# Sample latent attention with eight page slots, late value weights and another order of maximum and transposes

### Which function is being tuned?

```python
ckv_past = cache_ckv[l, page_table].reshape(Bd, past, KV_LORA)     # past 8192, KV_LORA 256
kr_past = cache_krope[l, page_table].reshape(Bd, past, QK_ROPE)    # QK_ROPE 32
...
s_past = jnp.einsum('bthc,bkc->bhtk', q_lat, ckv_past) + jnp.einsum('bthr,bkr->bhtk', q_rope, krope_past)
p, _ = masked_softmax_stats(jnp.concatenate([s_past, s_new], axis=-1) * MLA_SCALE, mask)
o_lat = einsum('bhtk,bkc->bthc', p, ckv)
...
o_a = jnp.einsum('bshc,chd->bshd', o_lat, w_uv).reshape(B, S, MIX_A)
```

### What was edited?

Eight page slots stand in place of seven; the room is found by loading the value weights late, into the place of the queries, and by placing a zeroed buffer in the host buffer. The two transfers of a page share one semaphore. On VectorE, the maximum of item 0 comes ahead of the transposes for item 1; in the other items it comes behind all six transposes of the next item. On ScalarE the shrink factor is made behind the exponentials, and the exponentials of the second window part go ahead of those of the item. TensorE's order is the same but for the merges near the end; the value product can be called in parts.

```diff
-    AHEAD = 7
+    AHEAD = 8
-    w_v = b.sb("w_v", [P, H_A * 2, VH])
+    w_v = [sample.q_rot[:], sample.q_lat[:].rearrange("p r s q -> p (r s) q")[:, 0:H_A, :]]
-    more = b.sb("more", [P, 2, M, KVL])
+    more = b.sb("more", [P, 3, M, KVL])
-    q_side = b.sb("q_side", [P, 2, DEC_B, Q])
+    q_side = host.buf[:, SEQ:SEQ + 2 * DEC_B * Q].rearrange("p (c s q) -> p c s q", c=2, q=Q)
-    slots = [more[:, 1, :, :], late.slots[4]] + late.slots[0:4] + [more[:, 0, :, :]]
+    slots = [more[:, 2, :, :], late.slots[4]] + late.slots[0:4] + [more[:, 0, :, :], more[:, 1, :, :]]
...
             if i == OUT_AT:
                 sp.wait_ge(scores_done, NPAIR)
+                for k in range(2):
+                    sp.dma_start(w_v[k], io["w_uv"][:, k * P:(k + 1) * P, :].rearrange("h p n -> p h n")).then_inc(consts, 16)
                 for k in range(4):
                     output.load_out(sp, k)
...
-        for l in range(EARLY, AHEAD):
+        for l in range(EARLY, AHEAD + 2):
             load_page(l)
         pool.memset(ways, 1.0).then_inc(ways_set, 1)
         pool.memset(ways_mask[:], 0.0).then_inc(ways_set, 1)
-        pool.memset(q_side[:], 0.0).then_inc(q_zero, 1)
+        pool.wait_ge(k_turned, 3 * EARLY)
+        pool.memset(q_side, 0.0).then_inc(q_zero, 1)
...
         for n in range(NPAIR):
             s = rider_before(n)
+            score(n, 0, CB + 1)
             if n == NPAIR - 1:
                 merges(0)
-            score(n)
             if s is not None:
                 turn_rows_probs(n, s, 0)
                 score_rows(s, 1)
+            elif n:
+                value(n - 1, 0, 3)
+            if s is not None:
                 value_rows(n, s, 0)
                 turn_rows_probs(n, s, 1)
             elif n:
-                if n == NPAIR - 1:
-                    merges(1)
-                value(n - 1)
+                value(n - 1, 3, M)
...
         def exponentials(n):
             s, g = divmod(n, PER_SAMPLE)
             act.wait_ge(biased, n + 1)
-            act.activation(shrink[:, n:n + 1], nb[:, s, g:g + 1], ACT.Exp, bias=nb[:, s, g + 1:g + 2], scale=-1.0)
             if n:
                 act.wait_ge(p_done, n)
...
+            act.activation(shrink[:, n:n + 1], nb[:, s, g:g + 1], ACT.Exp, bias=nb[:, s, g + 1:g + 2], scale=-1.0).then_inc(shrunk, 1)
...
             if s is not None:
                 exponentials_of_rows(s, 0)
                 keep_rows_probs(s, 0)
+                exponentials_of_rows(s, 1)
...
             exponentials(n)
             if s is not None:
-                exponentials_of_rows(s, 1)
                 keep_rows_probs(s, 1)
...
             if s is not None:
                 maxima_of_rows(s, 0)
+            if n == 0:
+                maxima(n)
             if ahead:
                 for k in range(3):
                     turn_keys(2 * n + 2, k)
-                if s is None:
-                    turn_keys(2 * n + 3, 0)
-            else:
-                keep_merged(0)
-            maxima(n)
-            if not ahead:
-                keep_merged(1)
-            if s is not None:
                 turn_keys(2 * n + 3, 0)
-                maxima_of_rows(s, 1)
-            if ahead:
+                if s is not None:
+                    maxima_of_rows(s, 1)
                 turn_keys(2 * n + 3, 1)
                 turn_keys(2 * n + 3, 2)
+            else:
+                for at in range(0, 4):
+                    combine(at)
+                keep_merged(0)
+            if n == LEFT + 1:
+                window_falls()
+            if n:
+                maxima(n)
```

More of the change, by code:

```diff
@@ L1953, in sample_attention @@
     ident2 = b.sb("ident2", [P, Q])
-    w_v = b.sb("w_v", [P, H_A * 2, VH])
+    w_v = [sample.q_rot[:], sample.q_lat[:].rearrange("p r s q -> p (r s) q")[:, 0:H_A, :]]
     shared = b.sb("shared", [P, DEC_B, Q])
     latT = b.sb("latT", [P, 2, H_A, NS])
+    pT = b.sb("pT", [P, 2, M, Q])
     keysT = b.sb("keysT", [P, 2, M, KVL])
     turned = [late.turned, keysT[:]]
-    more = b.sb("more", [P, 2, M, KVL])
+    acc_win = b.sb("acc_win", [P, 2, DEC_B, KVL + 2])
     gmax, gmax_win = b.sb("gmax", [P, 2]), b.sb("gmax_win", [P, 2])
@@ L1966, in sample_attention @@
     fall, z = (b.sb(n, [P, 2, DEC_B]) for n in ("fall", "z"))
-    acc_win = b.sb("acc_win", [P, 2, DEC_B, KVL + 2])
-    kr = b.sb("kr", [P, AHEAD, M * ROPE])
-    krT = b.sb("krT", [P, 2, 2, M * ROPE])
+    more = b.sb("more", [P, 3, M, KVL])
     qbT, kbT, qcT = (b.sb(n, [P, 2, NS]) for n in ("qbT", "kbT", "qcT"))
@@ L1975, in sample_attention @@
     k_rows = b.sb("k_rows", [P, WIN_TILES + REST_TILES, KVL])
+    v_rows = b.sb("v_rows", [P, WIN_TILES + REST_TILES, KVL])
     mem_kT = b.sb("mem_kT", [P, 2, NMEM])
@@ L1978, in sample_attention @@
     v_new = b.sb("v_new", [DEC_T, KVL])
+    restT = b.sb("restT", [P, 2, REST_TILES * P])
+    winT = b.sb("winT", [P, 2, GK])
+    kr = b.sb("kr", [P, AHEAD, M * ROPE])
+    krT = b.sb("krT", [P, 2, 2, M * ROPE])
     pT_win = b.sb("pT_win", [P, 2, HALF, P])
-    restT = b.sb("restT", [P, 2, REST_TILES * P])
     probs_win = b.sb("probs_win", [P, HALF, P])
-    winT = b.sb("winT", [P, 2, GK])
     probs = b.sb("probs", [P, M, P])
-    v_rows = b.sb("v_rows", [P, WIN_TILES + REST_TILES, KVL])
-    pT = b.sb("pT", [P, 2, M, Q])
-    q_side = b.sb("q_side", [P, 2, DEC_B, Q])
     ways_mask = b.sb("ways_mask", [P, WAYS])
+    q_side = host.buf[:, SEQ:SEQ + 2 * DEC_B * Q].rearrange("p (c s q) -> p c s q", c=2, q=Q)
     ways = winT[:].rearrange("p c n -> p (c n)")[:, 0:WAYS]
@@ L2001, in sample_attention @@
     consts = b.sem("consts")
-    ckv_loaded = [b.sem(f"ckv_loaded{i}") for i in range(AHEAD)]
-    kr_loaded = [b.sem(f"kr_loaded{i}") for i in range(AHEAD)]
+    page_loaded = [b.sem(f"page_loaded{i}") for i in range(AHEAD)]
     q_loaded = sample.q_loaded
-    k_turned, scores_done, max_done, biased, exp_done, p_done, pT_kept, pv_done, acc_done = (
-        b.sem(n) for n in ("k_turned", "scores_done", "max_done", "biased", "exp_done", "p_done", "pT_kept", "pv_done", "acc_done"))
+    k_turned, scores_done, max_done, biased, exp_done, shrunk, p_done, pT_kept, pv_done, acc_done = (
+        b.sem(n) for n in ("k_turned", "scores_done", "max_done", "biased", "exp_done", "shrunk", "p_done", "pT_kept", "pv_done", "acc_done"))
     win_turned, win_kept_act, win_kept_dve, win_scored, win_max, win_biased, win_exp_done, win_p_done, win_pT_kept, win_valued, win_acc = (
@@ L2016, in sample_attention @@
         b.sem(n) for n in ("win_moved", "win_link", "win_exp", "win_act", "mem_scaled", "win_dve", "win_stored"))
-    CONSTS, EARLY = 5, host.EARLY
+    CONSTS, EARLY = 4, host.EARLY
     def page_at(l):
@@ L2022, in page_at @@
         return pages_ahead[:, l - 1, :].rearrange("p (m c) -> p m c", c=KVL) if l < EARLY else slots[l % AHEAD]
-    loads_of = lambda l: 16 * (l // AHEAD + (1 if l % AHEAD >= EARLY else 0))
+    loads_of = lambda l: 32 * (l // AHEAD + (1 if l % AHEAD >= EARLY else 0))
     PAST_LINKS, WIN_LINKS = 9, 13
@@ L2060, in sync @@
             sp.dma_start(dst[0:W, 512:], io[name][:, 1024:]).then_inc(ways_loaded, 16)
-        sp.dma_start(w_v[:], io["w_uv"].rearrange("h (k p) n -> p (h k) n", p=P)).then_inc(consts, 16)
         for h in range(2):
@@ L2112, in load_page @@
             rows = bass.IndirectOffsetOnAxis(ap=rows_of[:, l:l + 1], axis=0)
-            pool.indirect_dma_start(kr[:, u, :], None, kr_rows, rows).then_inc(kr_loaded[u], 16)
+            pool.indirect_dma_start(kr[:, u, :], None, kr_rows, rows).then_inc(page_loaded[u], 16)
             if l >= AHEAD + EARLY:
@@ L2117, in load_page @@
                 pool.wait_ge(pv_done, 1)
-            pool.indirect_dma_start(slots[u].rearrange("p m c -> p (m c)"), None, ckv_rows, rows).then_inc(ckv_loaded[u], 16)
-        for l in range(EARLY, AHEAD):
+            pool.indirect_dma_start(slots[u].rearrange("p m c -> p (m c)"), None, ckv_rows, rows).then_inc(page_loaded[u], 16)
+        for l in range(EARLY, AHEAD + 2):
             load_page(l)
@@ L2127, in gpsimd @@
         pool.memset(ways_mask[Q:, WAYS - DEC_T:], NEG).then_inc(ways_set, 1)
-        for l in range(AHEAD, NP):
+        for l in range(AHEAD + 2, NP):
             load_page(l)
@@ L2160, in tensor, with score @@
     def tensor(pe, output):
-        def score(n):
+        def score(n, lo, hi):
             s = n // PER_SAMPLE
[L2163 to L2171, removed]
+            if lo == 0:
+                wait_for_keys(n, s)
+            for k in range(lo, hi):
                 for h in range(2):
@@ L2184, in score, with wait_for_keys @@
                         mm = pe.matmul(out, lhs, rhs, start=k == 0, stop=k == CB)
-            mm.then_inc(scores_done, 1)
+            if hi == CB + 1:
+                mm.then_inc(scores_done, 1)
+        def wait_for_keys(n, s):
+            if n:
+                pe.wait_ge(exp_done, n)
+            if n % PER_SAMPLE == 0:
+                pe.wait_ge(q_loaded[s % 2], 64 * (s // 2 + 1))
```

(38 more changed lines are left out.)

### Where does the old version spend its time?

One profiled execution on the slowest core, in us unless ns is written; L12 is line 12 of the kernel. 1 busy time (PEld: TensorE's weight loads), 2 busy tenths in 40 slices (PEclk: granted clock), 3 DMA queues, 4 the chain that ended last, 5 costly groups with the idle time before them and its releaser, 6 DMA issues. The chain is left out here.

```text
span 1924.0 us, 46544 instructions
## 1 busy us (share of the span) xinstructions
PE 1791.9 (93%) x18256; PEld 1390.1 (72%) x18256; DVE 1077.2 (56%) x2808; ACT 810.2 (42%) x1778; POOL 415.1 (22%) x567
## 2 busy tenths in 40 slices
PE   7999999998999899999999689888898899999998
PEld 6988988766787667776776456566665578888886
DVE  5343343787744676677766556556565753333333
ACT  5332322888723455565555122222222443333332
POOL 0111101274021230232012312223222311111110
PEclk9999999999999999999999799999999999999999
DMA  8746555733476410121102688989876564444442
GB/s 299 179 100 135 125 106 110 237 115 121 122 205 192 147 37 18 48 76 32 27 18 97 208 227 228 248 242 244 253 222 218 159 185 141 138 125 125 144 134 67
DMA packets 301357, 281.58 MB, mean 146 GB/s; under 512 B 145993, under 2 KB 262553, under 8 KB 292249
## 3 DMA queue, kind: packets, MB, share of 16 engines
q1 hardware_dynamic: 282824, 186.60, 38.6%
q0 software_dynamic: 18352, 92.44, 13.0%
HBM read 215.09 MB, written 55.48 MB: 141 GB/s over the span
## 5 line engine op out<-in xcount | busy, mean ns | idle before, releaser
L104 PE MATMUL proj_acc<-proj_w_hi,proj_x_hi 128*128 128x512 f32 (+2 forms) x512 | 182.0, 355 | 10.9 <-DVE proj_x_lo L362 8.5
L105 PE MATMUL proj_acc<-proj_w_lo,proj_x_hi 128*128 128x512 f32 (+2 forms) x512 | 181.6, 355 | 0.0
L106 PE MATMUL proj_acc<-proj_w_hi,proj_x_lo 128*128 128x512 f32 (+2 forms) x512 | 181.4, 354 | 0.0
L1851 DVE CUSTOM_DVE_ANT_0 mla_probs<-mla_scores,keep_in_rms 128x512 f32<-128x512 f32 x192 | 124.8, 687 | 59.3 <-PE mla_scores L1725 59.1
L1801 ACT ACTIVATE mla_probs<-mla_probs,mla_bias 128x256 f32<-128x256 f32 (+15 forms) x128 | 153.0, 1196 | 8.2 <-DVE mla_bias L1855 7.0
L1725 PE MATMUL mla_scores<-prompt_kr_parts,mla_q_parts 64*128 64x512 f32 (+3 forms) x640 | 135.1, 367 | 0.0
L104 PEld LDWEIGHTS proj_acc<-proj_w_hi,proj_x_hi 128*128 128x128 f32 x512 | 97.1, 190 | 22.3 <-issue 8.5
L105 PEld LDWEIGHTS proj_acc<-proj_w_lo,proj_x_hi 128*128 128x128 f32 x512 | 97.2, 190 | 10.6
L106 PEld LDWEIGHTS proj_acc<-proj_w_hi,proj_x_lo 128*128 128x128 f32 x512 | 97.1, 190 | 10.5
L2184 PE MATMUL dec_scores<-late_turned,sample_q_lat 32*64 32x256 f32 x2048 | 81.0, 400 | 20.8 <-issue 11.9
L883 ACT ACTIVATE win_probs<-win_probs,win_rec 128x256 f32<-128x256 f32 (+1 forms) x192 | 86.6, 453 | 19.8 <-DVE win_rec L919 19.2
(11 more groups left out here) (460 smaller groups left out, 4531.8 us busy)
## 6 DMA issues: line engine op xcount, KB each, us to landing
featT<-proj_blocks SPq DMA_DIRECT2D x68, 180.0 KB, 5.0
win_v_tile<-wv_out SPq DMA_DIRECT2D x75, 128.0 KB
memory_x_raw<-in_xT SPq DMA_DIRECT2D x17, 512.0 KB, 5.3
proj_rows<-in_x SPq DMA_DIRECT2D x17, 512.0 KB, 3.9
late_ckv<-in_xT SPq DMA_DIRECT2D x17, 512.0 KB, 6.7
late_ckv<-in_x SPq DMA_DIRECT2D x17, 512.0 KB, 3.9
y_out<-host_buf POOLq DMA_DIRECT2D x16, 512.0 KB, 6.4
late_ckv<-late_ckv SPq DMA_DIRECT2D x248, 32.0 KB, 1.9
```

Source lines behind the costliest of these rows:

```text
L104: pe.matmul(out, lh, rh, start=start, stop=False)
L105: pe.matmul(out, lh, rl, start=False, stop=False)
L106: return pe.matmul(out, ll, rh, start=False, stop=stop)
L1851: dve.tensor_tensor_reduce(probs[:, u % 2, w, c * CH:c * CH + wide], scores[:, n % 3, 0:wide], add, -MLA_SCALE, -LOWEST, ALU.add, ALU.min, ...
```

### How fast was the old version?

| what | value |
| --- | --- |
| median of 3 runs | 1923.71 us (1923.47 to 1935.4) |
| the profiled execution's own time | 1925.66 us |
| its span | 1924.0 us |
| PE busy over the span | 1791.9 us, 93% |
| DVE busy over the span | 1077.2 us, 56% |
| stretch 1200 to 1240 us: PE busy, DVE busy, DMA share | 34.11 us, 22.34 us, 0.88 |
| stretch 1280 to 1320 us: PE busy, DVE busy, DMA share | 33.78 us, 24.18 us, 0.92 |
| stretch 1110 to 1150 us: PE busy, DMA share, GB/s | 32.59 us, 0.98, 250 |
| maximum of an item (L2453), median | 1224 ns |
| exponentials of an item (L2372), median | 1095 ns |

### What was predicted before the run?

The prediction took TensorE to carry the sample stage, stopping when a page of keys is late. Its terms, -30 + 12 + 2 - 3 = -19 us, gave 1905 us, range 1887 to 1926.

### Did it help?

The kernel now needs 0.93% more time.

The changed kernel is slower. Its median is 1941.08 us (1941.02 to 1945.94, four runs) against 1923.59 us (1921.48 to 1935.4, four runs) of the kernel before on the same chip; the ratio is 1.0093 with a 95% interval of 1.0068 to 1.0118, so about 18 us.

What follows compares the result with a forecast made beforehand.

Steps and rivals of the forecast that it cites:

- the largest term: Sample stage: with eight slots, second pages are requested earlier; about 30 of VectorE's 36.1 us of page waits come back.
- The term for the rides: Eight items after a ride: maximum, exponential and turn come some 1.5 us later, behind window rows and two transposes; 12 us lost.
- The term for the late value weights: Value weights, 512 KB, go ahead of w_out, whose 9.44 us stand in the chain; 2 us lost.
- The term for the start: First window rows meet a queue that started earlier; 3 us gained.
- plain items: Items without a ride before them: maximum mostly waited for scores anyway, value products cover the rest; 0 to 5 us lost.
- The prediction's way to a slower kernel: Sample stage: bandwidth limits page loads, no wait returns, every item pays about 1 us; about 1950 us; over 1% slower 0.10.

### Why was the prediction wrong?

It forecast 1905 us, with a range of 1887 to 1926, and the kernel took 1941.08 us: slower by 18 us where it forecast 19 us faster.

The main cause of the outcome is the order on VectorE in the eight items behind a ride. (An item is the latent attention over two pages of keys, 32 in all; a ride is the window and memory attention of one sample, taken along between two items.) There the item's maximum now comes behind the window rows, which TensorE makes only after the item's scores, and behind two transposes. It starts 3.65 us after the scores instead of 0.04 us in seven of the eight items, the exponentials and all behind them come later, and TensorE stands idle before it may turn the item's probabilities: 25.1 us in eight waits, where it had been 6.2 us. No run has VectorE's order apart from ScalarE's, which put the window's exponentials ahead of the item's; but in the profile, in item 14, ScalarE waited 2.23 us for the late maximum, so its own order held nothing up. The two orders alone, put on the kernel before, make it 1.0095 times as long, the change as a whole 1.0093; taken out of the changed kernel, they leave 1.0012.

The step that failed is the largest term: 30 of the 36.1 us that VectorE had waited for late pages were to come off the time. The first half of that step was right: with eight slots the waits are gone, since the second page of an item can be requested most of an item earlier, and the DMA engines kept up. The second half, that they would come off the time, was wrong. VectorE waited for the pages mostly while TensorE was still busy with the scores of the current item. On the chain only what outlasts the scores counts: from the end of the scores to the start of the maximum, all items from 4 to 28 that are not behind a ride had 8.8 us before, 7.4 of it in five items. With eight slots, every maximum in its old place, the page requests at the start as before, and the late value weights and the moves at the end of the stage kept, the kernel took 1.0006 times the kernel before (0.9982 to 1.0029), so the interval leaves no gain of 4 us for these parts together. VectorE is the engine that is busy for 56% of the span; its idle time was read as if it were TensorE's.

The term for the rides, 12 us, had the right sign, and was too small: a maximum later by 1.5 us was assumed in eight items, the length of two transposes. The eight items grew by 18.3 us in the two profiles, 2.3 us each. The term left out that VectorE must first wait for the window rows (2.21 us idle in item 14), so that the maximum came 3.6 us later, the turn of the probabilities 2.1 us later in six of the eight items, and TensorE had nothing to do for 3.46 us in a row. The copy of the window's probabilities, for which TensorE waits last, adds at most 0.7 us of that. The Trainium skill, "PSUM — Partial Sum Buffer" (Engine vs sequencer instructions), says that "ScalarE/VectorE/GpSimdE queues are strict FIFO"; the trace agrees, the copy at 1298.44 following the exponentials though its input had been ready since about 1295.6. The term also left out the clock: in six of seven stretches of 4 us behind such a wait, TensorE's mean grant was 0.57 to 0.68 instead of 1.00, and from the turn to the next scores the eight items took 17.4 us instead of 13.4.

The term for the late value weights, 2 us, can be neither confirmed nor refuted: from the scores of the last item to the end the changed kernel took 2.7 us more (415.9 against 413.2 us), but the mean grant there was 0.98 against 0.99, and five further profiles with late value weights have 413.2 to 416.1 us, one without them 414.1 us.

The term for the start, 3 us gained, had the wrong sign. The first three items took 47.5 us instead of 40.4, as the further page requests ran under the scores of item 0. With the requests held back the three took 43.7 us, but the time of the kernel did not fall (1.0107 against 1.0093). In all six profiles that have the change's buffers and requests in whole or in part, the three took 43.1 to 47.5 us, so part of this loss has another cause, which stays open. Nothing was forecast for the end of the stage, where the last three items took 6.4 us less; six profiles with the moved merges and combinations have 28.5 to 31.0 us there, two without them 35.3 and 35.4 us.

For plain items the prediction allowed 0 to 5 us for the later maximum. With eight slots that holds (1.0006 with the maxima back and 0.9996 without). With seven it does not: the late pages then stand ahead of the maximum, and the kernel takes 0.0049 more, 9 us. So the eighth slot pays for the later maximum, and the two together give nothing.

The prediction's way to a slower kernel, with page loads limited by bandwidth and every item 1 us longer, gave 1950 us. That is nearer to the outcome than the forecast, but by luck: the page waits did go, and the loss sits in eight items.

### What carries over to other kernels?

The waits of an engine that is not the busiest are not time to be won; ask how far each outlasts the work of the engine that carries the stage, here 8.8 us of 36.1. When an operation is moved back in the fixed order of one engine, ask what it will now stand behind and what that itself waits for: here the maximum moved behind rows that TensorE makes only after the scores, and a delay priced at two transposes, some 1.5 us, became 3.6 us. Then follow the row of engines from there to the busiest one. The wait that a profile names is the one that ended last, and need not be the one that costs: here a copy was named, and a late maximum was behind it. A wait of TensorE that grows, as here from 0.78 to 3.46 us, can cost more than its length: the work behind it took another 4.0 us in eight items at the lower clock.

### What did the runs show of the hardware?

An idle time of 3.46 us (once 3.54) on TensorE was followed by a stretch of 4 us at a mean grant of 0.57 to 0.68 in six of seven cases of the changed kernel, and an idle time of 0.78 us never was, in seven cases each of the kernel before and of the changed one with that order put back. With only the new order of VectorE and ScalarE behind the rides put on the kernel before, two of seven such stretches stayed at 1.00; this one comes behind the same 3.46 us:

```profile
1300.50:1304.50 4.00, 4.00 (x106) 2.98 (x109) 1.75 (x3) 1.02 (x1) 0.00 (x0) 1.00 1.12 245
```

So a gap of that length may or may not lower the clock.

With the operands of all of them in place, TensorE started 20 matmuls in the 9.3 us from 1076.0 us on in the changed kernel, at a DMA share of 1.01 and 404 GB/s. The full DMA engines alone are not the reason: at a share of 1.06, and again at 1.03, it started 49 and 40 matmuls in 2 us just before and just after. It was back at its pace 1.5 us behind GpSimd's last page request of that row, and 1.6 us behind it in the kernel with fewer requests at the start. The cause is not shown.

From run to run of one and the same kernel, the time goes with the mean granted clock: of 25 runs of the kernel before, the shortest (1917.61 us) had 0.987 of full speed, the longest (1939.43 us) 0.976.
